# Head of a decoder-layer kernel: split first weight transfer, dt columns moved in the queue, norm weights turned by one product, idle products regrouped

### What is the reference?

```python
def rmsnorm(x, g):
    return _rms(x) * g

a = rmsnorm(h, norm_mix_g)
proj = a @ w_in                                  # (288, 1024) @ (1024, 2568)
z, xbc, dt_raw, u, v = jnp.split(proj, [512, 1536, 1544, 2056], axis=-1)
# causal convolution and SiLU of xbc, SSD scan with softplus(dt_raw), chunk mixing of u and v
h = h + jnp.concatenate([y, m], axis=-1) @ w_out
h = h + moe(rmsnorm(h, norm_moe_g))              # top 4 of 32 experts, 12 MB of weights each
h = h + (p @ w_ple_proj) * sigmoid(rmsnorm(h, norm_ple_g) @ w_ple_gate)
y = rmsnorm(h, norm_final_g)
```

### Which lines change?

The x/B/C weights arrive as five transfers (one contraction block, one block, then three pairs of blocks) in place of four pairs, and the projection of tiles 0 to 3 goes over block 0 and block 1 separately. The dt columns are issued behind the third of these transfers in place of behind the last. The norm weights of the first norm are loaded as 8 rows of 128 and turned by one product in place of eight; their row of `prow` is loaded as well, with the small parameters. The idle products were one behind each turned half and four at the end; they are one behind each of the first two pieces and three behind the last.

```diff
+        g8 = view(14336, P)[0:KD]
...
+        XBC_KS = [slice(0, 1), slice(1, 2), slice(2, 4), slice(4, 6), slice(6, 8)]
...
-            for q in range(4):
-                sp.dma_start(w_xbc[:, 2 * q:2 * q + 2, :], w_in[:, 2 * q:2 * q + 2, SSD:o]).then_inc(xbc_in[q], 16)
-            with nc.allow_non_contiguous_dma(reason="eight dt columns"):
-                sp.dma_start(w_dt, w_in[:, :, o:o + HEADS]).then_inc(S["dt_in"], 16)
+            for q, ks in enumerate(XBC_KS):
+                sp.dma_start(w_xbc[:, ks, :], w_in[:, ks, SSD:o]).then_inc(xbc_in[q], 16)
+                if q == 2:
+                    with nc.allow_non_contiguous_dma(reason="eight dt columns"):
+                        sp.dma_start(w_dt, w_in[:, :, o:o + HEADS]).then_inc(S["dt_in"], 16)
...
             o = open_bank("gx")
-            for k in range(KD):
-                mm = pe.transpose(o[:, k:k + 1], prow[0:1, k * P:(k + 1) * P], ident[0:1, 0:1])
-            close_bank("gx", mm)
+            close_bank("gx", pe.transpose(o[:, 0:KD], g8, ident[0:KD, 0:KD]))
...
                 for hf in range(2):
                     transposed(("xT", c, hf), h, c, 4 * hf)
-                    keep_clock(1, 7, idle_rows)
-            keep_clock(4, 7, idle_rows)
+                keep_clock(1 if c < 2 else 3, 7, idle_rows)
...
-                        pe.wait_ge(xbc_in[k // 2], 16)
+                        pe.wait_ge(xbc_in[k if k < 2 else k // 2 + 1], 16)
...
-            project_xbc(range(4), range(0, 2))
+            project_xbc(range(4), range(0, 1))
+            project_xbc(range(4), range(1, 2))
             project_xbc(range(4), range(2, 4))
...
-            pe.wait_ge(S["par_in"], 16 * 7)
+            pe.wait_ge(S["par_in"], 16 * 8)
...
-            act.dma_start(prow[0:1, :], I["norm_mix_g"]).then_inc(S["g_in"], 16)
+            act.dma_start(g8, I["norm_mix_g"].rearrange("a (k p) -> (a k) p", p=P)).then_inc(S["g_in"], 16)
+            act.dma_start(prow[0:1, :], I["norm_mix_g"]).then_inc(S["par_in"], 16)
```

More of the change, by code:

```diff
@@ L258, in build @@
             "gm_in xact_ok xdtd_ok xt_full xt_ready y_full y_ok y_out ygs yn_ok yo_ok ysb_ok z_in")
-        xbc_in = [ctx.enter_context(nc.semaphore(f"xbc_in{q}")) for q in range(4)]
+        xbc_in = [ctx.enter_context(nc.semaphore(f"xbc_in{q}")) for q in range(5)]
         x_in = [ctx.enter_context(nc.semaphore(f"x_in{c}")) for c in range(NCH)]
```

### Where does the old version spend its time?

How to read it: one execution, slowest core, us unless ns; L and a number is a source line. 1 busy time by engine, 2 the same in 40 slices (tenths; PEclk the granted TensorE clock), 3 DMA queues, 4 the chain that set the end, 5 groups by cost and what they waited for, 6 DMA issues and landing times.

```text
span 1141.0 us, 16346 instructions
## 1 busy us (share of the span) xinstructions
PE 1088.5 (95%) x6463; PEld 443.6 (39%) x6463; DVE 379.8 (33%) x966; ACT 156.2 (14%) x351; POOL 32.3 (3%) x79
## 2 busy tenths in 40 slices
PE   9999999999999999999998899999999898989896
PEld 6663454333333333333333243333333333333332
DVE  3866565232222323222221223131313131313155
ACT  3543122100000000000001010000000000000022
POOL 2300120000000000000000000000000000000000
PEclk9999999999999999999999899999999999999998
DMA  8923967999999999999999999999999999999941
GB/s 300 308 111 123 380 238 294 427 427 426 428 426 427 428 428 428 428 429 428 427 430 427 428 428 426 428 427 430 427 430 428 428 429 428 428 429 427 421 156 42
DMA packets 41748, 433.86 MB, mean 380 GB/s; under 512 B 6105, under 2 KB 7265, under 8 KB 17134
## 3 DMA queue, kind: packets, MB, share of 16 engines
q1 hardware_dynamic: 40224, 428.74, 89.9%
q0 software_dynamic: 1424, 4.47, 1.2%
q10 hardware_dynamic: 62, 0.14, 0.0%
HBM read 429.03 MB, written 4.30 MB: 380 GB/s over the span
## 4 chain that ended last, share of the span: by engine, by line
PE 68%; DMA 26%; DVE 3%; ACT 1%; issue 1%; DVEq 0%; SPq 0%; ACTq 0%
PE bank L1042 28%; DMA ring<-in_w_up_dram 26%; PE bank L1088 12%; PE bank L1026 6%; PE bank L626 6%; PE bank L748 3%; PE bank L1010 3%; PE bank L650 1%; PE bank L1072 1%; PE bank L608 1%; DVE arena L1544 1%; PE bank L1117 1%; PE bank L934 1%; PE bank L1007 1%; PE bank L1078 1%; PE bank L858 1%
## 5 line engine op out<-in xcount | busy, mean ns | idle before, releaser
L1042 PE MATMUL bank<-ring,aT 128*64 128x512 f32 x1536 | 348.6, 600 | 27.6 <-DMA ring<-in_w_up_dram 27.3
L1042 PEld LDWEIGHTS bank<-ring,aT 128*64 128x64 f32 x1536 | 106.8, 137 | 253.7 <-issue 200.4
L1088 PE MATMUL bank<-ring,arena 128*64 128x512 f32 x768 | 169.6, 594 | 0.2
L1957 DVE TENSOR_TENSOR h<-h,bank 128x512 f32<-128x512 f32 (+1 forms) x96 | 65.6, 684 | 179.5 <-PE bank L1026 177.2
L1042 PE MATMUL bank<-arena,aT 128*64 128x512 f32 x512 | 115.7, 596 | 3.5 <-DMA arena<-in_w_up_dram 3.5
L1974 DVE TENSOR_SCALAR arena<-bank 128x256 f32<-128x256 f32 x64 | 27.2, 424 | 236.1 <-PE bank L1042 234.8
L1983 DVE COPY aT<-bank 64x512 f32<-64x512 f32 x32 | 22.2, 694 | 245.0 <-PE bank L1088 245.0
L1386 ACT ACTIVATE arena<-arena 128x256 f32<-128x256 f32 x64 | 26.7, 417 | 549.3 <-DVE arena L1974 549.3
L1088 PEld LDWEIGHTS bank<-ring,arena 128*64 128x64 f32 x768 | 53.8, 137 | 100.9 <-issue 98.2
L1026 PE MATMUL bank<-aT,arena 128*128 128x512 f32 (+1 forms) x192 | 83.5, 622 | 1.4 <-DVE aT L1983 0.9
L1042 PEld LDWEIGHTS bank<-arena,aT 128*64 128x64 f32 x512 | 35.2, 136 | 77.7 <-issue 69.8
(11 more groups left out here) (341 smaller groups left out, 740.5 us busy)
## 6 DMA issues: line engine op xcount, KB each, us to landing
ring<-in_w_up_dram SPq DMA_DIRECT2D x96, 2048.0 KB, 32.6
ring<-in_w_down_dram SPq DMA_DIRECT2D x48, 2048.0 KB, 33.2
arena<-in_w_up_dram SPq DMA_DIRECT2D x32, 2048.0 KB, 33.0
arena<-in_w_down_dram SPq DMA_DIRECT2D x16, 2048.0 KB, 33.3
ring<-in_w_in_dram SPq DMA_DIRECT2D x3, 2048.0 KB, 13.3
ring<-in_w_in_dram SPq DMA_DIRECT2D x4, 1024.0 KB, 11.9
ring<-in_w_out_dram SPq DMA_DIRECT2D x1, 4096.0 KB, 13.8
ring<-in_w_ple_gate_dram SPq DMA_DIRECT2D x2, 2048.0 KB, 13.5
```

Source lines behind the costliest of these rows:

```text
L1042: mm = pe.matmul(bank[n][CAP * hf:CAP * hf + CAP, :], xT[:, odd, 2 * j + a, :], up_cols(x, j, a, hf, n), start=False, stop=(j == 3 and a = ...
L1088: mm = pe.matmul(bank[4][CAP * hf:CAP * hf + CAP, :], actT[:, b, t, :], tile_of(x, UP_TILES + t)[:, 1024 * b + 512 * hf:1024 * b + 512 * h ...
L1957: tt(part, part, bank[5 + j % 2][at:at + ROWS[c], :], ALU.add).then_inc(s_free[j % 2], 1)
```

### How fast was the old version?

| | before |
|---|---|
| time, median of 3 runs | 1142.45 us (1142.18 to 1144.15) |
| profiled execution: its own time, its span | 1142.76 us, 1141.0 us |
| TensorE busy (share of the span) | 1088.5 us (95%) |
| VectorE, ScalarE, GpSimd busy | 379.8, 156.2, 32.3 us |
| TensorE clock granted, mean over the span | 0.994 of full |
| moved by DMA | 433.86 MB, mean 380 GB/s |

### What was predicted before the run?

The prediction took the head as bound by the second row piece's arrival until 7.58 us, then by TensorE's own order of work. Four fewer idle products there gave 1142.45 - 0.9 = 1141.6 us, range 1139.9 to 1143.6 us.

### What happened to the run time?

Run time stayed within half a per cent, down by 0.27%.

The changed kernel takes 1140.05 us (median of 9 runs, 1139.57 to 1144.44). The kernel before, timed beside it, takes 1144.15 us (9 runs, 1142.18 to 1144.47). The ratio is 0.9973, with a 95% interval of 0.9965 to 0.9981, so 2.2 to 4.0 us less. The times of the kernel before fall into two groups 2 us apart (5 of these 9 runs above 1144), those of the changed kernel hardly (1 of 9), and both profiles here are of the lower group.

What follows compares the result with a forecast made beforehand.

Steps and rivals of the forecast that it cites:

- the sum: Whole kernel: 1142.45 us less 0.9 us, from four idle products fewer at the head, gives 1141.6 us.
- What is saved ahead of the second row piece is lost in the wait for it: Head: TensorE awaits the second row piece until 7.58 us; fewer norm and idle products only lengthen its 0.88 us standstill.
- Four idle products are worth 0.9 us: Head, behind the second row piece: eight idle products become four, about 0.9 us; projection would start near 10.3 us.
- The first weights should be there by then: Head: the first weights, half as large a transfer, should be there when the projection starts near 10.3 us.
- the way to a slower end: Pause before second piece grows to about 1.7 us, clock falls, some 3 us lost, 1145 us; chance of slower 0.08.
- The dt columns no longer hold anything: Dt columns landed at about 19.35 us, 0.8 us ahead of their products; further forward in the queue they hold nothing.
- Most of it reaches the end: Whole kernel: TensorE's products release the experts' transfers, so most of the 0.9 us should reach the end, 0.08%.

### Why was the prediction right in direction and short in size?

The forecast was 0.9 us less, 1141.6 us, most likely no change beyond 0.2%. Measured were 1140.05 us and 0.27% (0.19 to 0.35%). The changed kernel is faster for two reasons. In the two profiles 1.9 us come from the head, where TensorE begins the x/B/C products at 9.11 us in place of 11.17. A further 1.3 us come from one 16 KB transfer of instructions that no longer falls into the stream of expert weights, because TensorE's program became 12 products shorter. No term of the sum stood for the second reason, and the result lies inside the range, 1139.9 to 1143.6 us, only by the range's width.

Over all runs the head's share is smaller than in this pair. The median of the kernel before's lower group (31 of all its 63 runs) is 1142.40 us, that of the changed kernel 1140.05: 2.35 us, of which the 1.3 of the instruction transfer leave about 1.0 for the head. That is an estimate, and it is near the forecast's 0.9. So what the sum missed is in the main the instruction transfer.

**"What is saved ahead of the second row piece is lost in the wait for it": this step failed.** The forecast took the landing of that piece, 7.53 us, as fixed. In the changed kernel TensorE began to turn it at 6.36 us and waited for nothing. With the norm-weights part alone it began at 6.44 us, with all weight transfers still of 1 MB, so the smaller transfers are not needed for that. It is no fixed time either: with the changed kernel's head, and nothing added but 12 waits far behind it, TensorE waited for the piece until 6.93 us, and with the loads of the kernel before and only the idle products regrouped the piece was there at 6.79 us. So at least 0.7 us of the 7.53 can be the spread from one execution to the next; whether the order of the small loads moves the piece at all is open.

**"Four idle products are worth 0.9 us": right, at the head.** With the ten idle products of the kernel before put back into the changed kernel, five more than it has, the start of the x/B/C products moved from 9.11 to 10.12 us, 0.2 us for each, and 0.75 us of that is left at 527 us. Regrouping the idle products alone in the kernel before gave nothing (1143.18 against 1142.72 us): in the profiled execution TensorE's clock rose to 2.4 GHz only at 10.2 us in place of 4.3.

**"The first weights should be there by then": right but for 0.3 us, and it is the split that makes it so.** With the four 1 MB transfers put back, and the dt columns behind them, TensorE stood 1.36 us for the first transfer in the profiled execution. Its clock then fell to 1.2 GHz for 3.4 us, and at 529 us the kernel was 2.8 us behind the changed one. In the changed kernel the wait for weights among the first products is 0.3 us. The forecast had named such a fall of the clock as the way to a slower end, behind another pause; in the changed kernel's profile it did not happen.

**"The dt columns no longer hold anything": agrees.** They landed at 13.3 us and their products ran at 18.25. At their old place in the queue they would have been late by 0.4 to 1.1 us: there they landed at 19.3 us in the kernel before and at 18.7 to 18.8 us in three other runs. This is an estimate from these times; no run shows it.

**"Most of it reaches the end": right.** The 1.9 us of the head are still 1.93 us at 569 us.

**What the sum lacked: the length of TensorE's program.** The expert weights keep all 16 DMA engines busy (100.3% of them from 640 to 780 us), and into this stream fall transfers of instructions, 16 KB in about 1.07 us each. In the first pass of its second expert loop the kernel before loaded six such blocks from 640 to 780 us, the changed one five; the sixth came only after the experts, at 1093.9 us. The weight tiles land 4.9 us apart; the one that follows the sixth block came 6.32 us behind the one ahead of it, and all later tiles kept that delay. The five blocks before it left no mark: the tiles of that time land as regularly as those behind. The reading that fits is that the DMA engine that carries the sixth block falls behind its 15 fellows, and that a tile is there only when its last engine has delivered; the last packets of the stream follow one another at 0.6 us, as on one engine. The traces do not name the engine, and why the first five blocks cost nothing is open. That the block is the cause is shown both ways. With 12 satisfied waits added, in a pause of TensorE, the changed kernel loaded the sixth block again at 739.1 us, one gap between tiles was 6.44 us again, and the weights of 881 us came 1.57 us later relative to those of 527 us; its time was 1141.98 us. With the idle products of the head put back and six others, ahead of the first expert, taken away in their place, the sixth block was gone and so was the delay. In the three profiles with five blocks the stretch between these two transfers was 352.4 us, in the five with six 353.6 to 353.9; each of these five has one gap of 6.2 to 6.4 us, at 742 to 744 us, and the other three have none above 4.91. The Trainium skill says of this, on its page "Runtime: NRT & Kernel Launch", section "Instruction fetch mechanics", that instructions come in 16 KiB blocks of 256 by a DMA queue of the sequencer's own, and that the cost of crossing into a new block is "mostly hidden". The blocks' size agrees with the 16384-byte packets here. Hidden the sixth block was from TensorE (busy for 139.68 of the 140 us from 640 to 780 us in both kernels), but not from the weights.

A rival for this part is TensorE's clock. Behind its pause at about 630 us the profile of the kernel before has 6.8 us at 1.2 GHz, and the changed kernel's has none. The fall even goes together with the sixth block in all eight profiles: the five that have the block have it (3.4 to 6.8 us), the three without do not. But the landings rule it out: through the fall, from 632.4 to 639.2 us, the changed kernel stays 1.9 us ahead, and the whole step comes 100 us later, at the tile behind the block. The runs agree: with the norm weights alone, three runs with a mean clock of 0.998 took 1142.0 to 1142.6 us, and the changed kernel at 0.994 and 0.995 took 1140.27 and 1139.59. A mean of 0.998 leaves room for 3.4 to 5.7 us at the lower level; every profile has 4.9 to 6.9 us of it at the end of its span, so those three runs had no fall of 3.4 us besides.

Left open: how large the head's gain is on the average, beyond the estimate of 1.0 us. It is 1.9 us in the profiled pair, but 0.8 us with the 12 waits added (weights at 527.53 against 528.37 us). And the kernel before had 32 of its 63 runs in a group 2 us above the other, mostly at the same mean clock of 0.996, where the kernel with only the new norm weights, and the changed one with its idle products put back, had one run of ten each. That group raises the measured gain, and no profile is of it.

### What carries over to other kernels?

A part of a head that gives nothing alone (an earlier load, a smaller transfer, fewer idle products) can count once the next wait behind it is removed too, so judge such parts together, by the row of the first product, and in more than one profile, as a landing there can differ by 0.7 us. Where a stream of weights fills all DMA engines, look at the instruction transfers that fall into it: a dozen instructions more or fewer ahead of a loop can move one in or out. Here the last of six cost the stream 1.3 to 1.6 us and the five before it nothing; the gaps between landings show which. Idle products that seem spare should be taken out one place at a time, with the granted clock of the stretch behind them in view.

### What did the runs show of the hardware?

Removing twelve products moved a 16 KB instruction transfer by 350 us, from 741.5 to 1093.9 us, and one such transfer of 1.07 us delayed the weights by 1.3 to 1.6 us for good, where the five before it delayed nothing. The landing of a row piece differed by 0.7 us between two executions with the same loads. With five idle products among the turned pieces in place of ten, TensorE's clock stayed at 1.2 GHz until 10.2 us in one of four profiles; in the other three it rose at 4.1 to 5.5 us. With six idle products taken away ahead of the first expert the profiled execution had 13.7 us at 1.2 GHz there and took about 5.5 us more than the fastest runs of the same kernel.
